# mLSTM to attention: the barrier replaced by single waits, preparations placed within the mLSTM steps, five projections within its last chains

## The diff under test

The barrier and its semaphore are gone; the first projections wait for the single semaphores that free their PSUM banks, and the banks of the ten blocks are assigned anew. The mLSTM's buffers are laid out again so that each region that the attention prepares early is free: the key buffers from the middle of the mLSTM, the weight slots from step 52. GpSimd, and no longer VectorE, writes zeros, over 128 partitions in place of 64; the mask goes to the place of the lambda vector. Five projections come ahead of the transposes of steps 62 and 63. In the norm the load of the first value and gate weights (1 MB each of w_in) is issued behind tile 25 and not at the start. The vector for the attention's norm is loaded once the first norm has used its buffer.

```diff
@@ norm_pool
         load_qk(e, 0)
-        load_vo(e, 0)
...
             n_rs.on(e.tensor_tensor(out=sc0[0:r, 4 * n + 2:4 * n + 3], ..., op=ALU.pow))
+            if n == 25:
+                load_vo(e, 0)
@@ mlstm_pool, in the loop over j, ahead of ones(j + 1), gate(j + 1) and root(j)
+            if j == 20:
+                t_set.on(e.memset(KTa, 0.0))
+            if j == 24:
+                t_set.on(e.memset(KTb, 0.0))
+            if j == 28:
+                mask_ld.on(e.dma_start(out=maskb, in_=mkd.rearrange("p (r q) -> p r q", r=2)), 16)
+                e.wait_ge(t_set.h, 2)
+                kaug_ld.on(e.dma_start(out=KTa[64:68, :], in_=kaugd), 16)
+                kaug_ld.on(e.dma_start(out=KTb[0:4, :], in_=kaugd), 16)
+            if j == 30:
+                e.wait_ge(gA_ld.h, 32)
+                t_set.on(e.tensor_scalar(out=gbcA, in0=gbcA, scalar1=1.0 - LAM_INIT, scalar2=None, op0=ALU.mult))
+            if j == 52:
+                e.wait_ge(m_v.h, 48)
+                e.wait_ge(m_og.h, 48)
+                e.wait_ge(q_mm.h, 3 * NG)
+                load_wd(e, 0)
+                load_wd(e, 1)
             ...
+        e.wait_ge(q_mm.h, NGT)
+        t_set.on(e.memset(QTa, 0.0))
+        e.wait_ge(q_o.h, NGT)
+        t_set.on(e.memset(QTb, 0.0))
+        e.wait_ge(m_v.h, 64)
+        e.wait_ge(m_og.h, 64)
+        t_set.on(e.memset(Vg[:, :, 128:129], 1.0))
@@ mlstm_pe, at its end
-        stage_c(62)
-        stage_c(63)
@@ attn_sp
+        e.wait_ge(n_hb.h, NJ)
         gA_ld.on(e.dma_start(out=gbcA, in_=vb[:, VB_DAG:VB_DAG + 1024].partition_broadcast(128)), 16)
@@ attn_pool
-        mask_ld.on(...)
-        e.wait_ge(t_set.h, 4)
-        kaug_ld.on(...)
-        kaug_ld.on(...)
-        load_wd(0)
+        e.wait_ge(t_set.h, 6)
         for m in range(4):
             load_qaug(0, m)
-        load_wd(1)
@@ attn_pe
+        e.wait_ge(q_cv.h, NGT)
+        project(ORDER[0], 6)
+        project(ORDER[1], 7)
+        e.wait_ge(m_va.h, 128)
+        project(ORDER[2], 0)
+        e.wait_ge(m_km.h, 64)
+        e.wait_ge(m_mt.h, 64)
+        project(ORDER[3], 1)
+        e.wait_ge(m_e.h, n_upd(62))
+        project(ORDER[4], 5)
+        stage_c(e, 62)
+        stage_c(e, 63)
+        e.wait_ge(m_sq.h, 64)
+        project(ORDER[5], 4)
+        project(ORDER[6], 3)
+        e.wait_ge(m_o.h, 64)
+        project(ORDER[7], 2)
+        for n in (8, 9):
+            e.wait_ge(t_kv.h, EVAC[ORDER[n - 8]])
+            project(ORDER[n], UPBANK[n])
         e.wait_ge(mask_ld.h, 16)
         e.wait_ge(kaug_ld.h, 32)
-        for n, blk in enumerate(ORDER[0:10]):
-            if n >= 8:
-                e.wait_ge(t_kv.h, EVAC[ORDER[n - 8]])
-            project(blk, UPBANK[n])
+        e.wait_ge(t_set.h, 6)
         e.wait_ge(t_kv.h, EVAC[ORDER[9]])
         scores(0)
@@ attn_dve
-        e.wait_ge(gA_ld.h, 32)
-        c = v_self.on(e.tensor_scalar(out=gbcA, in0=gbcA, scalar1=1.0 - LAM_INIT, scalar2=None, op0=ALU.mult))
-        v_self.on(e.memset(Vg[:, :, 128:129], 1.0))
-        t_set.on(e.memset(KTa[64:128, :], 0.0))
-        t_set.on(e.memset(KTb[0:64, :], 0.0))
-        t_set.on(e.memset(QTa[64:128, :], 0.0))
-        t_set.on(e.memset(QTb[0:64, :], 0.0))
-        e.wait_ge(v_self.h, c)
         for n, blk in enumerate(ORDER[0:10]):
+            if n == 2:
+                e.wait_ge(t_set.h, 6)
             evacuate(blk, UPBANK[n])
@@ the stages
 mlstm_sp(sp), mlstm_pool(pool), mlstm_act(act), mlstm_dve(dve), mlstm_pe(pe)
-phase_end([m_o, m_t, m_rs, m_c, q_o, v_self, a_self, m_tr, m_e, m_sq, q_th, n_cpa, n_cpv, m_vo, m_os])
-for e in (pe, dve, act, pool):
-    enter(e)
 attn_sp(sp), attn_pool(pool), attn_act(act), attn_dve(dve), attn_pe(pe)
```

More of the change, by code:

```diff
@@ L154, in emit @@
     a_self = sig('a_self')
-    bar = sig('bar')
     gA_ld = sig('gA_ld')
@@ L311, in emit @@
     KTm2 = [MA.take([128, S], BF16) for _ in range(2)]
[L312 to L316, removed]
+    cacc = [MA.take([128, 384], F32) for _ in range(4)]
     pre = TA.take([128, NT, 8], F32)
@@ L319, in emit @@
     SPp_f = TA.take([128, NT * 4], F32)
+    tmpg_f = TA.take([128, NT * 4], F32)
+    SPs_f = TA.take([128, NPAIR * 4], F32)
+    assert TA.off <= T0 + 16384
+    TA = Arena(big, T0 + 16384, T0 + 24704)
+    Wv1 = TA.take([128, 8, 256], BF16)
+    Wo1 = TA.take([128, 8, 256], BF16)
+    TA = Arena(big, T0 + 24704, T0 + 28800)
+    Wqk1 = [TA.take([128, 8, 128], BF16) for _ in range(2)]
+    TA = Arena(big, T0 + 28800, T0 + 32896)
+    tt = [TA.take([128, 384], F32) for _ in range(2)]
+    TA = Arena(big, T0 + 32896, T0 + 45184)
+    Wqk0 = [TA.take([128, 8, 128], BF16) for _ in range(2)]
+    Wv0 = TA.take([128, 8, 256], BF16)
+    Wo0 = TA.take([128, 8, 256], BF16)
+    Wqk = [Wqk0, Wqk1]
+    Wv = [Wv0, Wv1]
+    Wo = [Wo0, Wo1]
+    TA = Arena(big, T0 + 45184, TOT)
     As_f = TA.take([128, NT * 4], F32)
@@ L322, in emit @@
     Gd_f = TA.take([128, NPAIR * 4], F32)
-    tmpg_f = TA.take([128, NT * 4], F32)
-    SPs_f = TA.take([128, NPAIR * 4], F32)
     def v3(a):
@@ L405, in hp @@
         return j // NPAIR, j % NPAIR
+    TA = Arena(big, T0, TOT)
+    KTa = TA.take([128, S], BF16)
+    KTb = TA.take([128, S], BF16)
+    Vg = TA.take([128, NT, 130], BF16)
+    QTa = TA.take([128, S // 2], BF16)
+    QTb = TA.take([128, S // 2], BF16)
+    TW = TA.off
+    WS = [TA.take([128, 8, 128], BF16) for _ in range(8)]
+    Wd = [WS[0:3], WS[3:6]]
+    TB = TA.off
+    Pb = [TA.take([128, 2, 512], BF16) for _ in range(3)]
+    Oe = TA.take([128, 8, 129], F32)
+    dn = TA.take([128, 8], F32)
@@ new lines, in emit @@
+    dl = TA.take([128, 4], F32)
+    ms = TA.take([128, 4], F32)
+    rs4 = TA.take([128, 4], F32)
+    o1 = TA.take([128, 4, 128], F32)
+    of = TA.take([128, 4, 128], F32)
+    abf = TA.take([128, 4, 128], BF16)
+    maskb = lamb[:, 0:128].bitcast(BF16).rearrange("p (r q) -> p r q", r=2)
+    mask_ld = sig('mask_ld')
+    kaug_ld = sig('kaug_ld')
+    qaug_ld = [sig('qaug_ld%d' % m) for m in range(4)]
+    wd_ld = [[sig('wd_ld%d%d' % (s, j)) for j in range(3)] for s in range(2)]
+    t_set = sig('t_set')
@@ new lines, in emit @@
+    t_pj = sig('t_pj')
+    t_kv = sig('t_kv')
+    t_s = sig('t_s')
+    t_e = sig('t_e')
+    t_av = sig('t_av')
+    t_oc = sig('t_oc')
+    t_sq = sig('t_sq')
+    t_rs = sig('t_rs')
+    t_ab = sig('t_ab')
+    t_tr = sig('t_tr')
+    t_at = sig('t_at')
+    UPFRONT = [('k', 0), ('v', 0), ('q', 0), ('k', 1), ('v', 1), ('q', 1), ('q', 2), ('k', 2), ('v', 2), ('k', 3)]
+    SLOT = {0: (0, 'v', 3), 4: (0, 'k', 4), 8: (1, 'q', 0), 12: (0, 'v', 4), 16: (0, 'k', 5), 20: (0, 'v', 5), 24: (1, 'q', 1),
+            28: (0, 'q', 3), 32: (0, 'k', 6), 36: (0, 'v', 6), 40: (0, 'k', 7), 44: (0, 'v', 7), 48: (1, 'q', 2), 52: (1, 'k', 0),
+            56: (1, 'v', 0), 60: (1, 'k', 1), 64: (1, 'v', 1), 68: (1, 'k', 2), 72: (1, 'v', 2), 76: (1, 'k', 3)}
@@ new lines, in emit, with slot @@
+    UPBANK = [6, 7, 0, 1, 5, 4, 3, 2, 6, 7]
+    ORDER = [(0, kind, b) for kind, b in UPFRONT]
+    for h_ in range(8):
+        for n_ in range(0, 80, 4):
+            dh, kind, b = SLOT[n_]
+            if h_ + dh < 8:
+                ORDER.append((h_ + dh, kind, b))
+    NTH = {blk: n for n, blk in enumerate(ORDER)}
+    EVAC = {}
+    evac_n = 0
+    for blk in ORDER:
+        evac_n += 1 if blk[1] == 'v' else 2
+        EVAC[blk] = evac_n
+    def slot(h, n):
+        if n % 4:
+            return None
+        dh, kind, b = SLOT[n]
+        return (h + dh, kind, b) if h + dh < 8 else None
@@ new lines, in tile_of, with col0, oreg, load_wd @@
+    def tile_of(T):
+        h, n = T // 80, T % 80
+        m = 0 if n < 8 else 1 if n < 24 else 2 if n < 48 else 3
+        return h, m, n - 4 * m * (m + 1)
+    END = {7: 0, 23: 1, 47: 2, 79: 3}
+    def col0(m, i):
+        return (i - 8 * m) // 2 * 128 if i >= 8 * m else 0
+    def oreg(a, u):
+        if u < 3:
+            return bank(4 + a)[:, u * 129:(u + 1) * 129]
+        return bank(6)[:, a * 129:(a + 1) * 129]
+    def load_wd(e, h):
+        for j, c0 in ((1, C_K), (2, C_V), (0, C_Q)):
+            wd_ld[h % 2][j].on(e.dma_start(out=Wd[h % 2][j], in_=wslice(c0 + h * 128, 128)), 16)
@@ L463, in mlstm_pool, with stage_c @@
             root(j)
+        e.wait_ge(q_mm.h, NGT)
[5 more added lines that the diff above has]
+        t_set.on(e.memset(Vg[:, :, 128:129], 1.0))
+    def stage_c(e, j):
+        e.wait_ge(m_t.h, j + 1)
+        e.wait_ge(m_oe.h, min(j + 4, 64))
+        if j:
+            e.wait_ge(m_o.h, j)
+        for jj in range(2):
+            ins = e.transpose(out=bankb(2)[:, 512 + jj * 128:640 + jj * 128], in_=mtok[j % 2][:, jj * 128:(jj + 1) * 128],
+                              identity=identb)
+        m_tr.on(ins)
     def mlstm_pe(e):
@@ L541, in stage_b @@
                 m_u.on(e.matmul(bank(5)[:, 0:257], lhsT=Km[s][:, 1, :], rhs=Va[s][:, 1, 0:257], start=False, stop=True))
[L543 to L551, removed]
         for n in range(2):
@@ L568, in mlstm_pe @@
```

(8 more changed lines are left out.)

## The computation

```python
def reference(...):                          # B=4, S=4096, D=1024
    h = rms_norm(x, norm_mix_g[l])
    proj = h @ w_in[l]
    da_q, da_k, da_v, ml_q, ml_k, ml_v, ml_if, ml_o, mg = jnp.split(proj, SPLIT_POINTS, axis=-1)
    a_out = diff_attention(da_q, da_k, da_v, ...)        # 8 heads, causal, ALiBi, two softmaxes each
    qk = jax.nn.silu(causal_conv(jnp.concatenate([ml_q, ml_k], axis=-1), conv_w[l], conv_b[l]))
    m_out = mlstm(ml_qc, ml_kc, ml_v, ...)               # 4 heads, chunkwise matrix memory, a scan over S
    gate = jax.nn.sigmoid(mg + b_merge[l])
    merged = g_a * (a_out @ w_branch_a[l]) + g_m * (m_out @ w_branch_m[l])
    x = x + merged @ w_out[l]
    hm = rms_norm(x, norm_mlp_g[l])
    x = x + jnp.square(jax.nn.relu(hm @ w_ff1[l])) @ w_ff2[l]
    return rms_norm(x, norm_final_g)
```

## Baseline

| what | us |
|---|---|
| median of 3 runs (lowest to highest) | 2156.54 (2154.46 to 2157.09) |
| the profiled execution: its time, its span on the slowest core | 2156.66, 2155.5 |
| spans of the 8 cores | 2145.9 to 2155.5 |
| TensorE, VectorE, ScalarE, GpSimd busy over the span | 1949.3, 938.7, 1002.8, 513.4 |
| norm: first square on ScalarE to last gate matmul on TensorE | 18.1 to 90.7 |
| last copy of the mLSTM on ScalarE ends | 486.0 |
| three attention weight loads, their issue on GpSimd | 2.69 |
| one root on GpSimd within a step (L446) | 0.55 |

### Profiler output for the unedited kernel

How to read it: one execution, slowest core, us unless ns; L and a number is a source line. 1 busy time by engine, 2 the same in 40 slices (tenths; PEclk the granted TensorE clock), 3 DMA queues, 4 the chain that set the end, 5 groups by cost and what they waited for, 6 DMA issues and landing times.

```text
span 2155.5 us, 45810 instructions; the slowest of 8 cores (2145.9 to 2155.5 us)
## 1 busy us (share of the span) xinstructions
PE 1949.3 (90%) x15842; PEld 1222.2 (57%) x15842; DVE 938.7 (44%) x1849; ACT 1002.8 (47%) x1640; POOL 513.4 (24%) x831
## 2 busy tenths in 40 slices
PE   3689889884999999999999999999999899999996
PEld 3557667662676667666767676644444444444442
DVE  4668677774435353535353535222116221221225
ACT  4546556550666666666666666621223311111132
POOL 5535444352000000000000000122322423323241
PEclk9999999996999999999999999999999999999999
DMA  9700202004010101010101000434438322222002
GB/s 244 162 2 2 31 2 31 2 2 43 2 17 2 17 2 16 2 16 2 17 2 16 2 2 2 40 50 40 40 40 202 82 40 40 40 40 40 1 37 120
DMA packets 99852, 80.16 MB, mean 37 GB/s; under 512 B 71368, under 2 KB 82504, under 8 KB 99624
## 3 DMA queue, kind: packets, MB, share of 16 engines
q0 software_dynamic: 88864, 40.33, 16.0%
q1 hardware_dynamic: 10768, 36.91, 5.1%
HBM read 109.15 MB, written 8.39 MB: 55 GB/s over the span
## 4 chain that ended last, share of the span: by engine, by line
PE 69%; DVE 13%; issue 8%; ACT 4%; POOL 2%; DMA 2%; DVEq 1%; ACTq 0%; SPq 0%; POOLq 0%
PE psum L1368 10%; PE psum L1152 10%; PE psum L908 10%; PE psum L927 9%; PE psum L1380 8%; PE psum L948 5%; PE psum L940 5%; PE psum L490 3%; PE psum L477 3%; DVE big L686 2%; ACT big L999 2%; PE psum L513 2%; PE psum L1272 2%; DVE big L1038 1%; DMA big<-xl 1%
## 5 line engine op out<-in xcount | busy, mean ns | idle before, releaser
L999 ACT ACTIVATE big<-psum 128x1024 bf16<-128x1024 f32 (+3 forms) x640 | 550.7, 894 | 282.0 <-PE psum L911 152.3
L908 PE MATMUL psum<-big 128*128 128x512 bf16 (+3 forms) x1280 | 353.9, 347 | 36.4 <-ACT big L999 28.9
L927 PE MATMUL psum<-big 128*128 128x129 bf16 x4352 | 351.6, 220 | 0.8 <-DVE big L1023 0.4
L927 PEld LDWEIGHTS psum<-big 128*128 128x128 bf16 x4352 | 288.2, 98 | 105.3 <-issue 3.4
L1380 PE MATMUL psum<-big 128*128 128x512 bf16 x1024 | 223.1, 379 | 6.8 <-DVE big L1407 6.8
L1407 DVE TENSOR_TENSOR big<-psum,big 128x512 f32<-128x512 f32 x128 | 87.2, 690 | 323.0 <-PE psum L1380 322.8
L1368 PE MATMUL psum<-big 128*128 128x512 bf16 x1024 | 223.7, 381 | 0.0
L1152 PE MATMUL psum<-big 128*128 128x512 bf16 x1024 | 222.2, 379 | 0.0
L1391 ACT ACTIVATE big<-psum 128x512 f32<-128x512 f32 x128 | 76.3, 597 | 308.4 <-PE psum L1368 305.6
L948 PE MATMUL psum<-big 128*128 128x512 bf16 x768 | 183.0, 381 | 29.9 <-DMA big<-w_in 28.5
L865 POOL DMA_DIRECT2D big<-qaug x32 | 16.3, 509 | 739.5 <-PE psum L911 739.5
(11 more groups left out here) (154 smaller groups left out, 2450.2 us busy)
## 6 DMA issues: line engine op xcount, KB each, us to landing
big<-xl SPq DMA_DIRECT2D x48, 512.0 KB, 9.5
big<-w POOLq DMA_DIRECT2D x8, 2048.0 KB, 14.6
big<-w_in POOLq DMA_DIRECT2D x48, 256.0 KB, 6.0
out<-big SPq DMA_DIRECT2D x16, 512.0 KB, 2.7
big<-w_in POOLq DMA_DIRECT2D x8, 512.0 KB, 13.2
big<-vb SPq DMA_DIRECT2D x5, 512.0 KB, 5.6
big<-w_a POOLq DMA_DIRECT2D x8, 256.0 KB, 6.7
big<-w_m POOLq DMA_DIRECT2D x8, 256.0 KB, 7.2
```

What stands on the lines that cost most here:

```text
L908: ins = e.matmul(bk[:, c0:512], lhsT=KTx[:, i * 128:(i + 1) * 128], rhs=QTx[:, m * 512 + c0:(m + 1) * 512], start=True, stop=True)
L927: ins = e.matmul(oreg(a, u), lhsT=Pb[T % 3][:, a, u * 128:(u + 1) * 128], rhs=Vg[:, i, 0:129], start=(i == 0 and (u == 0 or (u == 3 and a ...
L999: t_e.on(e.activation(out=Pb[T % 3][:, :, c0:512], in_=psum[:, 2 * (T % 2):2 * (T % 2) + 2, c0:512], func=AF.Exp, scale=0.125))
```

## Measured

The kernel now needs 1.4% less time.

| | median us | executions | ratio to before, 95% interval |
|---|---|---|---|
| before | 2156.69 | 4 | |
| after | 2125.07 | 4 | 0.9857 [0.9844, 0.9869] |

31.6 us less, 1.4%. The profiled execution took 2126.74 us; the spans of its cores go from 2114.2 to 2125.7 us.

What follows compares the result with a forecast made beforehand. The prediction took a chain of waits between mLSTM and attention, not a full engine or bandwidth, to set the pace at the change. Its terms, 2156.5 - 35 + 6 - 5 = 2122.5, gave 2123 us, range 2113 to 2134.

Steps and rivals of the forecast that it cites:

- 35 us off: Between mLSTM and attention: first scores at about 501 us in place of 536, all of it on the path.
- All ten projections: Ahead of the first scores: 17.7 us at full clock, in place of 20.33 us at a mean granted clock of 0.87.
- the four last transposes and the copies behind the last projection: Ahead of the first scores: about 2 us allowed on top of the ten projections.
- the two that stand behind the last step: GpSimd's zero blocks after its last mLSTM step: 3.5 us each, query copies a little later, ending near 491 us.
- The strongest way to a slower kernel: GpSimd's zeros several times slower than 3.47 us, holding steps and copies 40 us: 2157 us; within 0.2% 0.02, slower 0.01.
- 6 us for memsets, scale and eleven issues: In the mLSTM steps: 6 us added for GpSimd's two large memsets, a multiplication and eleven load issues.
- a block longer than one step's slack: GpSimd within the mLSTM steps: such a block delays root and gate and with them the tokens; within the 6 us.
- 5 us off: In the norm: 2 MB of weights leave the queue ahead of x, ScalarE waits 10.9 us there; net 5 us off.
- the sum of 2122.5 us: Whole kernel: 2156.5 - 35 + 6 - 5 = 2122.5 us.

## Afterwards

### Why the prediction held, and which of its sizes were off

**The main cause.** The 31.6 us come from the stretch between the last token write of the mLSTM and the first scores of the attention: 49.7 us before, 18.7 after, on the median of the eight cores. Before, zeros on VectorE, row and weight issues on GpSimd and the landing of the weights stood in a row behind the barrier, and on the slowest core TensorE was idle for 28.49 us ahead of its first projection. What removed that is that this work was done early, not that the barrier went. With the barrier put back and all else kept the stretch took 24.3 us and the kernel 2127.85 us, 2.8 more than the changed one. With no barrier, but the preparations behind the last step, the stretch took 45.8 us and the kernel 2145.66 us, and TensorE again waited 26.88 us for weights. With the early preparations and no barrier, but the transposes of steps 62 and 63 ahead of the first projection as before, it took 23.4 us; so nearly all of what the barrier costs is the order that it forces.

**The size of that part.** The prediction took 35 us off. On the slowest core it was 51.9 us against 18.6, 33.3 us; on the median core 31.0, as three cores, this one among them, had waited 2 to 3 us longer than the others before. Two small things were priced too low. All ten projections were taken at full clock, but the first took 3.19 us, where one in the full-clock stretch takes 1.8. TensorE had waited 2.02 us for VectorE just before, and the granted clock was 0.51 from there to the projection. And for the four last transposes and the copies behind the last projection 2 us were allowed; the transposes, with a copy of ScalarE between them, held the projections up by 1.0 us and the scores came 2.2 us behind the last projection.

The Trainium skill, "TensorE: Matmul & The Clock Gate", section "What's actually happening", says that the throttled clock is the default and that activity releases it. The trace agrees: behind the idle 28.49 us the first eight matmuls took 3.57 us, in the full-clock stretch eight take 1.89 us.

**The zero blocks on GpSimd.** The prediction let each of the two that stand behind the last step take 3.5 us, the time of VectorE's first block. But these blocks have half the columns: VectorE had written its own of 64x2048 in 1.76 us. GpSimd's took 1.81 and 1.80 us, and the two large ones within the steps 3.51. The small ones held up the query copies by 1.07 us, and TensorE projected longer than that. The strongest way to a slower kernel, blocks several times as long, is ruled out by these rows.

**The mLSTM: a near sum without the right terms.** The prediction added 6 us for memsets, scale and eleven issues; nine issues stand within the steps, and it was 4.5 us (4.9 on the slowest core). That the sum came near is in part luck: more than half of the 4.5 us is lost clock, which the prediction did not have. Step by step, each counted from the first value matmul, against the kernel before:

| token write of step | later than before by (slowest core) | what lies between |
|---|---|---|
| 19 | -0.2 | |
| 27 | 0.0 | zeros in steps 20 and 24 (3.51 us each) |
| 32 | 0.5 | issues in step 28, scale in step 30 |
| 33 | 1.8 | start of head 2 |
| 48 | 3.2 | start of head 3 |
| 52 | 4.6 | six weight issues (5.35 us) |
| 63 | 4.9 | |

On the median core the same stretches gave 0.2 us for the zeros, 0.5 for issues and scale, 1.3 and 1.1 for the two head starts, 0.3 between them (not followed up) and 1.2 behind step 50. The prediction had said itself that only a block longer than one step's slack delays the tokens, and then put one price on all of the work; by that rule 7 us of zeros cost 0.2 us here. With the issues taken one per step and the scale one step later, both in one edit, the same work cost 0.8 us in all, and the kernel took 2120.43 us.

The 0.5 us at the scale is a wait of VectorE, not of GpSimd's root and gate. The scale took GpSimd 2.79 us, where VectorE had done it in 0.69 us in the kernel before. It pushed the gate multiplication of that step beside a VectorE instruction that otherwise runs alone. Timeline after:

```profile
291.30 2.79 POOL L566 TENSOR_SCALAR big<-big 128x1024 f32<-128x1024 f32 x1
...
294.18 1.16 DVE L817 SCALAR_TENSOR_TENSOR big<-big 128x384 bf16<-128x384 f32 x1
294.20 0.71 POOL L532 TENSOR_TENSOR big<-big 128x256 f32<-128x256 f32 x1
```

One step earlier the same VectorE instruction took 0.56 us. In its 1.16 us the 0.71 us of GpSimd lie. Three of the profiled kernels have the scale in step 30 and thus 24 cores that run this step. On 22 of them VectorE came off worse in this way (1.14 to 1.16 us). On the other two, one in the kernel with the barrier put back and one in that with the transposes of steps 62 and 63 put back ahead of the first projection, GpSimd did:

```profile
290.86 0.56 DVE L820 SCALAR_TENSOR_TENSOR big<-big 128x384 bf16<-128x384 f32 x1
290.89 1.11 POOL L533 TENSOR_TENSOR big<-big 128x256 f32<-128x256 f32 x1
```

There the tokens lost nothing at the scale. The Trainium skill, "SBUF — State Buffer", section "SBUF: two separate sides", says that a VectorE instruction with two SBUF inputs and a GpSimd instruction that reads SBUF take a shared port pair by an exclusive lock. By that rule a memset, which reads nothing, does not block it. The trace agrees with both: the same VectorE instruction, started while GpSimd still wrote zeros, kept its 0.56 us, and here the two multiplications ran one after the other, in either order.

The 1.3 and 1.1 us more at the starts of heads 2 and 3 are the clock. There TensorE waits about 4.8 us for the convolutions, and the granted clock falls. Timeline at the start of head 2, before:

```profile
321.58 2.79 PE L477 MATMUL psum<-big 128*128 128x393 bf16 x8 [4.80 <-DVE big L686]
...
324.37 2.11 PE L490 MATMUL psum<-big 128*128 128x256 bf16 x16
```

and after:

```profile
319.31 2.79 PE L607 MATMUL psum<-big 128*128 128x393 bf16 x8 [4.80 <-DVE big L804]
...
322.11 3.39 PE L620 MATMUL psum<-big 128*128 128x256 bf16 x16
```

The wait is the same, 4.80 us, and so is the first group behind it. But the sixteen value matmuls that follow took 3.39 us in place of 2.11. The windows over them, before and after:

```profile
324.37:326.32 1.95, 1.95 (x19) 1.68 (x18) 0.00 (x0) 1.36 (x3) 0.43 (x2) 0.90 1.18 75
```

```profile
322.11:325.33 3.22, 3.22 (x18) 2.34 (x17) 0.00 (x0) 1.36 (x3) 0.54 (x2) 0.53 1.28 94
```

The granted clock, third from the end, is 0.90 before and 0.53 after: the half clock (1.2 of 2.4 GHz) lasted longer. The loss goes with the 0.5 us of the scale. The 22 cores where VectorE lost at the scale all needed 3.3 to 3.5 us for these sixteen matmuls. The two cores of the same kernels where it did not lose needed 2.0 us and had no extra time at head 3 either. With the scale one step later VectorE's instruction ran alone on all eight cores, and all eight needed 1.9 to 2.0 us. So the two go together on all 32 cores. How a shift of half a microsecond lengthens the half clock is not shown: no run made that shift alone.

**The norm.** The prediction took 5 us off. The median core gained 4.8, but the slowest core of the profiled run only 1.2 us (last gate matmul 90.7 to 89.5). Moved alone in the kernel before, the load gave 3.6 us (2152.22 us). The mechanism held: on that core ScalarE's 10.9 us of waits for x are gone, and from the first square to the last gate matmul the norm took 66.8 us in place of 72.6. What the prediction missed is the start, where the first square waits for a small vector load. It landed at 20.4 us in place of 15.8 on that core, and most of the gain went there.

On that core the prediction thus took off 1.7 us too much between the stages and 3.8 us too much in the norm, and added 1.1 us too much in the mLSTM. Two parts that it left out nearly cancel there: 1.5 us less between the last gate matmul and the first value matmul, 1.2 us more behind the first scores. Against the median of the executions the sum of 2122.5 us was 2.6 us too low; that it came so near is partly these errors against each other.

### What to carry to other kernels

A barrier shows up as a long gap, but the gap is mostly the work that stands in a row behind it: move that work ahead first. Taking the barrier away, with the new order behind it, then gave 5.6 of the 31.0 us here; with the work still behind the last step it gave 3.9. Work put on a helper engine within a step loop is nearly free up to that step's slack (two blocks of 3.5 us cost 0.2 us, one of 5.35 us cost 1.2); with the long one split, a piece per step, 0.5 was left. Look also at what such a block pushes the helper's next instruction beside: a scale of 2.79 us shifted one multiplication and cost 0.5 us there, and 2.4 us of clock went with it. One step later it cost next to nothing. The order at a seam counts too: independent matmuls ahead of transposes that wait for the last chain gave 4.7 us.

### What was not expected of the hardware

- The start of the norm hangs on a small vector load. The first squares started at 17.1 to 18.9 us on the eight cores before. With 2 MB less in the queue they were spread wider, 16.9 to 22.7 us after the change and 16.8 to 21.8 with the load moved alone; less traffic at the start did not bring that load in sooner on every core. Why it lands late on some is open.
- A shift of about half a microsecond can be followed by a longer time on the half clock: on 22 of 24 cores the tokens came 0.5 us late at the scale, and then 1.3 and 1.1 us more at the next two head starts; on the two cores without the shift neither was there.
- A VectorE multiplication with both inputs in SBUF and one of GpSimd ran one after the other: 0.56 us alone and 1.16 beside GpSimd's 0.71, or 0.56 with GpSimd's stretched to 1.11. Beside a memset of GpSimd it kept its 0.56 us.
- On GpSimd a memset of 128x4096 bf16 took 3.51 us, as VectorE needed 3.47 us for 64x4096, but a scale of 128x1024 float32 took it 2.79 us against 0.69 us on VectorE. One issue of a 128-column weight load occupies GpSimd for 0.9 to 0.97 us.
